# The second perceptron projection as seven half-size products per quarter, written by tokens

## The edit

The hidden width is now taken in four quarters of 1024 columns. Each quarter has eight units of `mlp_w1`, then the product of the quarter's hidden values (512 tokens x 1024) with 1024 rows of `mlp_w2`. This product is divided into 2 x 2 blocks (256 tokens, 512 hidden columns, 512 outputs) and made by Strassen's scheme (Winograd's form) in seven block products instead of eight. The hidden values are the stationary operand and the weights move, so the result comes by tokens; `xT` is turned to tokens during the first quarter's input units, with the 32 transposes that stood at the end before. VectorE makes four sums of weight blocks in place and three sums of hidden values per tile, ScalarE makes the high parts of the product weights, GpSimd their low parts, in the same ring of four slots (two slots for one product). The high and low parts of the input units stay on GpSimd. Each product is added by VectorE to one or two blocks of `xT`, with the norm's factor. The last product is done by token tile, and the output is stored from `xT` in eight pieces. The mask table `gdn_levels` shares memory with the new buffers.

The diff, cut to its core:

```diff
+OPERANDS = {"A11": 0, "S3": 1, "A12": 2, "A22": 3, "S1": 4, "S2": 5, "S4": 6}
+PRODUCT = [("A11", "B11", "U", True), ("S1", "B11", "V", True), ("S2", "B11", "U", False), ("A22", "B11", "W", True),
+           ("S4", "B22", "V", False), ("S3", "B12", "U", False), ("A12", "B21", "W", True)]
+READS = [[("U", 0, 0, 1)], [("V", 1, 1, 1)], [("U", 0, 1, 1)], [("W", 1, 0, -1)],
+         [("V", 0, 1, 1)], [("U", 1, 0, 1), ("U", 1, 1, 1)], [("W", 0, 0, 1)]]
+SUMS = [("T1", "B11", "B12", "B11"), ("T2", "B11", "B22", "B11"), ("T4", "B11", "B11", "B21"), ("T3", "B12", "B22", "B12")]
+SUM_OF = {1: "T1", 2: "T2", 3: "T4", 5: "T3"}
+BLOCKS = {"B11": 0, "B12": 1, "B21": 2, "B22": 3}
+PER = IN_UNITS + 2 * PRODUCTS
...
+            load_in(0, range(RING))
+            load_in(0, (4, 5))
+            e.wait_ge(*V.at("nfss"))
+            load_block(0, "B11")
+            load_in(0, (6, 7))
+            load_block(0, "B12")
+            load_in(1, range(RING))
+            load_block(0, "B22")
+            load_block(0, "B21")
+            for q in range(1, QUARTERS):
+                e.wait_ge(*G.at(f"w_lo{q - 1}31"))
+                load_block(q, "B11")
+                e.wait_ge(*G.at(f"w_lo{q - 1}41"))
+                e.wait_ge(*V.at(f"T3{q - 1}1"))
+                load_block(q, "B22")
+                e.wait_ge(*G.at(f"w_lo{q - 1}51"))
+                load_block(q, "B12")
+                e.wait_ge(*G.at(f"w_lo{q - 1}61"))
+                load_block(q, "B21")
+                load_in(q, range(RING, IN_UNITS))
+                if q + 1 < QUARTERS:
+                    load_in(q + 1, range(RING))
...
+            def split_in(q, j):
+                n, s = q * IN_UNITS + j, in_slot(q, j)
+                x = raw[:, n % RING, :, :]
+                e.wait_ge(raw_full[n % RING], (total_units + n) // RING * 16 + 16)
+                e.wait_ge(*slot_used(PER * q + j - RING))
+                e.tensor_scalar(wh[:, s, :, :], x, 1.0, 1.0, ALU.mult, ALU.mult).then_inc(*G.done(f"f_hi{q}{j}"))
+                e.wait_ge(*G.at(f"f_hi{q}{j}"))
+                for k0 in (0, KT // 2):
+                    low = e.tensor_tensor(wl[:, s, k0:k0 + KT // 2, :], x[:, k0:k0 + KT // 2, :],
+                                          wh[:, s, k0:k0 + KT // 2, :].bitcast(F32), ALU.subtract)
+                low.then_inc(*G.done(f"f_lo{q}{j}"))
+            def weights_low(q, i, h):
+                s = product_slot(q, i, h)
+                e.wait_ge(*AC.at(f"w_hi{q}{i}{h}"))
+                e.tensor_tensor(flat(wl[:, s, :, :]), block_half(PRODUCT[i][1], h), flat(wh[:, s, :, :]).bitcast(F32),
+                                ALU.subtract).then_inc(*G.done(f"w_lo{q}{i}{h}"))
+            for q in range(QUARTERS):
+                for j in range(IN_UNITS):
+                    split_in(q, j)
+                    if j >= 5:
+                        weights_low(q, (j - 5) // 2, (j - 5) % 2)
+                weights_low(q, 1, 1)
+                for i in range(2, PRODUCTS):
+                    for h in range(2):
+                        weights_low(q, i, h)
...
+            def token_out(k):
+                e.wait_ge(*PE.at(f"x_turned{k}"))
+                e.activation(xT[:, k, :], ob[k % 2][:, :], ACT.Copy).then_inc(*AC.done(f"x_tokens{k}"))
+            def relu(q, j):
+                e.wait_ge(*PE.at(f"fi{q}{j}"))
+                if q or j >= 6:
+                    e.wait_ge(*V.at(f"y_lo{q if j >= 6 else q - 1}{j + 4 if j < 4 else j + 2 if j < 6 else j - 2}"))
+                e.activation(y_pair(j), acc[j % 2][:, :].rearrange("p (a n) -> p a n", a=2), ACT.Relu)\
+                 .then_inc(*AC.done(f"y_relu{q}{j}"))
+            def combos_high(q, j):
+                e.wait_ge(*V.at(f"y_sum{q}{j}"))
+                src, dst = ((ykeep[:, j, 0:2, :], ych[:, 0:2, j, :]) if j < 4 else
+                            (ygroup[j % 2][:, :, :], ych[:, 2:7, j - 4, :]))
+                e.activation(dst, src, ACT.Copy).then_inc(*AC.done(f"y_hi{q}{j}"))
+            def weights_high(q, i, h):
+                of = PRODUCT[i][1]
+                e.wait_ge(*(V.at(f"{SUM_OF[i]}{q}{h}") if i in SUM_OF else (block_in[of], 16 * q + 16)))
+                e.wait_ge(*slot_used(PER * q + IN_UNITS + 2 * i + h - RING))
+                e.activation(flat(wh[:, product_slot(q, i, h), :, :]), block_half(of, h), ACT.Copy)\
+                 .then_inc(*AC.done(f"w_hi{q}{i}{h}"))
+            for q in range(QUARTERS):
+                for j in range(IN_UNITS):
+                    if q == 0:
+                        token_out(j)
+                    relu(q, j)
+                    combos_high(q, j)
+                    if j >= 4:
+                        weights_high(q, (j - 4) // 2, (j - 4) % 2)
+                for i in range(PRODUCTS - 2):
+                    for h in range(2):
+                        weights_high(q, i + 2, h)
         @block.tensor
         def _(e):
@@ -2365,37 +2464,86 @@
             out_flat("xa_out", V.at("x_lo2"), 4, late=(3, V.at("x_lo3")))
...
+            def product_free(q, i):
+                chain = PRODUCT[i][2]
+                before = [n for n in range(i) if PRODUCT[n][2] == chain]
+                if before or q:
+                    n = before[-1] if before else max(n for n in range(PRODUCTS) if PRODUCT[n][2] == chain)
+                    return V.at(f"x_read{q if before else q - 1}{n}")
+                return {"U": AC.at(f"x_tokens{KT - 1}"), "V": V.at("nfroot"), "W": V.at("nfroot")}[chain]
+            def product_block(q, i, k, t):
+                of, _, chain, start = PRODUCT[i]
+                s, c = product_slot(q, i, k // 2), OPERANDS[of]
+                high, low = (x[:, c, k, t * P:(t + 1) * P] for x in (ych, ycl))
+                bank, n = CHAIN[chain][t][:, :], 4 * (k % 2)
+                w, v = flat(wh[:, s, n:n + 4, :]), flat(wl[:, s, n:n + 4, :])
+                e.matmul(bank, high, w, start=(start and k == 0), stop=False, skip_group_check=True)
+                e.matmul(bank, low, w, start=False, stop=False, skip_group_check=True)
+                return e.matmul(bank, high, v, start=False, stop=(k == 3), skip_group_check=True)
+            def product_quarter(q, i):
+                e.wait_ge(*product_free(q, i))
+                by_token = q == QUARTERS - 1 and i == PRODUCTS - 1
+                for h in range(2):
+                    e.wait_ge(*G.at(f"w_lo{q}{i}{h}"))
+                    if by_token:
+                        continue
+                    for k in (2 * h, 2 * h + 1):
+                        if i == 0:
+                            e.wait_ge(*V.at(f"y_lo{q}{k}"))
+                        if i == 1:
+                            e.wait_ge(*V.at(f"y_lo{q}{4 + k}"))
+                        for t in range(2):
+                            last = product_block(q, i, k, t)
+                    last.then_inc(*PE.done(f"fp{q}{i}{h}"))
+                if by_token:
+                    for t in range(2):
+                        for k in range(4):
+                            last = product_block(q, i, k, t)
+                        last.then_inc(*PE.done(f"last{t}"))
+            order = [(0, 0), (0, 1)]
+            for k in range(KT):
+                order += [(1, k)] + ([(0, k + 2)] if k + 2 < KT else [])
+            for b, k in order:
+                in_block(0, b, k, b == 0)
+            for q in range(QUARTERS):
+                for j in range(IN_UNITS):
+                    if q or j >= 2:
+                        for k in range(KT):
+                            in_block(q, j, k)
+                    if q == 0 and j:
+                        if j == 2:
+                            e.wait_ge(*V.at("nfss"))
+                            columns(e, dg, 0, "first", "last", "nfcols")
+                        tokens_turned(j - 1)
+                        if j == IN_UNITS - 1:
+                            tokens_turned(j)
+                for i in range(PRODUCTS):
+                    product_quarter(q, i)
...
+            def squared(q, j):
+                o = y_pair(j)
+                e.wait_ge(*AC.at(f"y_relu{q}{j}"))
+                e.tensor_tensor(o, o, o, ALU.mult).then_inc(*V.done(f"y_raw{q}{j}"))
+            def combos(q, j):
+                e.wait_ge(*V.at(f"y_raw{q}{j}"))
+                if j < 4:
+                    e.tensor_tensor(ykeep[:, j, 1, :], ykeep[:, j, 0, :], ykeep[:, j, 2, :], ALU.subtract)\
+                     .then_inc(*V.done(f"y_sum{q}{j}"))
+                    return
+                g = ygroup[j % 2]
+                step(e, e.tensor_tensor(g[:, 2, :], ykeep[:, j - 4, 2, :], g[:, 1, :], ALU.add), V)
+                step(e, e.tensor_tensor(g[:, 3, :], g[:, 2, :], ykeep[:, j - 4, 0, :], ALU.subtract), V)
+                e.tensor_tensor(g[:, 4, :], g[:, 0, :], g[:, 3, :], ALU.subtract).then_inc(*V.done(f"y_sum{q}{j}"))
+            def combos_low(q, j):
+                e.wait_ge(*AC.at(f"y_hi{q}{j}"))
```

(132 more changed lines are left out.)

## The computation

```python
hm = rms_norm(x, norm_mlp) @ mlp_w1              # [512, 1024] @ [1024, 4096]
x = x + jnp.square(jax.nn.relu(hm)) @ mlp_w2     # [512, 4096] @ [4096, 1024]
return x
```

## Baseline

| what | value |
|---|---|
| median of 3 timed launches | 1789.66 us (1789.11 to 1792.14) |
| span of the profiled launch | 1786.1 us |
| TensorE matmul busy | 1751.6 us (98%), 9182 matmuls |
| TensorE weight load busy | 1466.1 us (82%) |
| VectorE busy | 935.4 us (52%) |
| ScalarE busy | 474.9 us (27%) |
| GpSimd busy | 1101.4 us (62%) |
| chain that ended last | TensorE 91%, VectorE 6%, rest 3% |

### Profiler output for the unedited kernel

How to read it: one execution, slowest core, us unless ns; L and a number is a source line. 1 busy time by engine, 2 the same in 40 slices (tenths; PEclk the granted TensorE clock), 3 DMA queues, 4 the chain that set the end, 5 groups by cost and what they waited for, 6 DMA issues and landing times.

```text
span 1786.1 us, 26166 instructions
## 1 busy us (share of the span) xinstructions
PE 1751.6 (98%) x9182; PEld 1466.1 (82%) x9182; DVE 935.4 (52%) x1537; ACT 474.9 (27%) x963; POOL 1101.4 (62%) x844
## 2 busy tenths in 40 slices
PE   6999999999999999999999999998999999999998
PEld 4888888888988888888888778886788778888887
DVE  4754727465455455554553698797466463213311
ACT  4121221211222223222321226644442522002200
POOL 3657555689754545554447658975055688667863
PEclk9999999999999999999999999999999999999999
DMA  9523222285423223322323332201032333333331
GB/s 353 175 86 95 76 82 76 83 323 165 141 85 87 76 68 93 91 78 67 90 77 95 95 88 59 72 18 43 1 118 59 90 99 98 102 94 94 94 101 52
DMA packets 282163, 176.00 MB, mean 99 GB/s; under 512 B 6064, under 2 KB 272624, under 8 KB 280816
## 3 DMA queue, kind: packets, MB, share of 16 engines
q1 hardware_dynamic: 275024, 151.01, 28.7%
q10 hardware_dynamic: 7072, 24.07, 3.7%
HBM read 172.31 MB, written 2.62 MB: 98 GB/s over the span
## 4 chain that ended last, share of the span: by engine, by line
PE 91%; DVE 6%; SPq 1%; DMA 1%; ACT 0%; issue 0%; ACTq 0%; DVEq 0%
PE acc L405 14%; PE acc L407 14%; PE acc L406 14%; PE ob L405 4%; PE ob L407 4%; PE ob L406 4%; PE acc L435 3%; PE acc L437 3%; PE acc L436 3%; PE sc L1710 2%; PE acc L453 2%; PE acc L454 2%; PE acc L455 2%; SPq L713 1%; PE sc L1615 1%; PE ob L1722 1%
## 5 line engine op out<-in xcount | busy, mean ns | idle before, releaser
L805 POOL TENSOR_TENSOR wl<-raw,wh 128x512 fp32r<-128x512 f32 x456 | 639.3, 1422 | 19.3
L802 POOL TENSOR_SCALAR wh<-raw 128x1024 fp32r<-128x1024 f32 (+1 forms) x232 | 272.6, 1175 | 567.3 <-PE acc L407 138.3
L405 PE MATMUL acc<-hh,wh 128*128 128x512 f32 x800 | 325.0, 406 | 1.4 <-ACT sq L1485 1.2
L407 PE MATMUL acc<-hh,wl 128*128 128x512 f32 x800 | 313.3, 392 | 0.0
L406 PE MATMUL acc<-hl,wh 128*128 128x512 f32 x800 | 312.7, 391 | 0.0
L405 PEld LDWEIGHTS acc<-hh,wh 128*128 128x128 f32 x800 | 151.1, 189 | 35.7 <-issue 2.7
L407 PEld LDWEIGHTS acc<-hh,wl 128*128 128x128 f32 x800 | 150.7, 188 | 32.8
L406 PEld LDWEIGHTS acc<-hl,wh 128*128 128x128 f32 x800 | 151.1, 189 | 32.1 <-issue 2.4
L405 PE MATMUL ob<-Yh,wh 128*128 128x512 f32 x256 | 100.6, 393 | 0.0
L407 PE MATMUL ob<-Yh,wl 128*128 128x512 f32 x256 | 99.8, 390 | 0.0
L406 PE MATMUL ob<-Yl,wh 128*128 128x512 f32 x256 | 99.7, 390 | 0.0
(11 more groups left out here) (575 smaller groups left out, 3706.3 us busy)
## 6 DMA issues: line engine op xcount, KB each, us to landing
raw<-in_att_w_in SPq DMA_DIRECT2D x64, 512.0 KB, 3.9
raw<-in_mlp_w SPq DMA_DIRECT2D x64, 512.0 KB, 3.8
raw<-in_ret_w_in SPq DMA_DIRECT2D x48, 512.0 KB, 3.7
ada_w<-in_ada_w ACTq DMA_DIRECT2D x8, 1536.0 KB, 7.2
raw<-in_w_in SPq DMA_DIRECT2D x23, 512.0 KB, 3.6
ada_w<-in_ada_w SPq DMA_DIRECT2D x16, 512.0 KB, 9.1
raw<-in_ret_w_out SPq DMA_DIRECT2D x16, 512.0 KB, 4.1
raw<-in_att_w_out SPq DMA_DIRECT2D x16, 512.0 KB, 4.0
```

The source lines that it names most:

```text
L405: e.matmul(bank[:, :], wh[:, s, k, :], rhs_high(k), start=(start and k == 0), stop=False)
L407: last = e.matmul(bank[:, :], wl[:, s, k, :], rhs_high(k), start=False, stop=(stop and k == k1 - 1))
L802: e.tensor_scalar(wh[:, s, 0:k1, :], raw[:, s, 0:k1, :], 1.0, 1.0, ALU.mult, ALU.mult).then_inc(high_done, 1)
L805: low = e.tensor_tensor(wl[:, s, k0:k0 + KT // 2, :], raw[:, s, k0:k0 + KT // 2, :], wh[:, s, k0:k0 + KT // 2, :].bitcast(F32), ALU.subtract)
```

## Timing with the edit

Run time went up by 4.4%.

The changed kernel takes 1868.22 us (median, 1867.55 to 1871.09), the kernel before 1790.89 us beside it (median of four launches, three of them those of the table ahead): ratio 1.044, 95% interval 1.0423 to 1.0457, so about 77 us slower. The span grew from 1786.1 to 1865.9 us.

The account below looks back on a forecast made before the run. TensorE was taken to bound this part, with serial operand preparation stalling it: a quarter takes about 100 us instead of 81, 4 x 19 = 76 lost, 21.5 gained, near +52 with the first quarter's prefilled ring; 1842 us, range 1815 to 1872.

Parts of the forecast that it names:

- The main cause: GpSimd's queue: the first product's low part, waiting for ScalarE's high part, stands ahead of input unit 6's split.
- about 8.5 us stall at unit 6 and 1.5 at unit 7: TensorE's predicted waits at input units 6 and 7 of a quarter, for splits late in GpSimd's queue.
- 14 us from unit 4's relu to unit 6's split: Serial chain before unit 6: 7 us with handovers, plus 2.9 and 4.1, against 5.4 us of TensorE cover.
- the chain up to the high part: Relu, square, previous low, three sums, wide high copy and ScalarE's weight high part: 7 us with handovers.
- the low part: GpSimd's low part of a 1024-wide slot of product weights, put at 2 x 1.448 = 2.9 us.
- the split: GpSimd's whole split of an input unit, put at 4.1 us.
- A quarter takes about 100 us instead of 81: Each quarter of the hidden width, with TensorE's waits added to its 81 us of matmuls; 4 x 19 = 76 lost.
- The products' waits: Products 1 to 3 wait for in-place block sums, later halves for GpSimd's 2.9 us pace: another 9 us or so.
- near +52 with the prefilled ring of the first quarter: Net forecast: 76 us lost, 21.5 gained, with the first quarter's ring already filled, near +52 us.
- The 32 turning transposes stay, only earlier: TensorE's transposes of tokens keep their number and only move earlier; no size of their own was given.
- The saving: Second projection goes from 768 matmuls to 672; 96 less are worth 21.5 us, all on the path.

## Looking back

### Why the prediction was right, and where it missed

- The forecast was slower, 1842 us with 1815 to 1872; measured was 1868.22, near the upper end, 77 us over the kernel before instead of 52. The main cause was named: GpSimd works its queue in order, and there a low part of product weights that waits for a long chain on ScalarE and VectorE stands ahead of the split of an input unit. In the trace TensorE waited 51.0 us for the splits of units 6 and 7, in eight waits, and with the eight splits of each quarter put ahead of the low parts, nothing else changed, the kernel took 1825.07 us, 43.2 us less.
- TensorE's waits were put at "about 8.5 us stall at unit 6 and 1.5 at unit 7" in a quarter; they are 7.81 and 0.55 to 1.50 us in the second to fourth quarter. Of the sum behind this, 14 us from unit 4's relu to unit 6's split, 13.2 were measured (second quarter), but the pieces were off both ways: the chain up to the high part took 5.4 us instead of 7, the low part 2.34 instead of 2.9, and the split 5.3 instead of 4.1, with VectorE at work beside it.
- "A quarter takes about 100 us instead of 81": from unit 6 to unit 6 it is 100.5 and 100.4 us. That the total came out is in part luck. The products' waits were put at some 9 us a quarter and are about 4.5 (2.63, 0.30 and 1.46 in the second quarter); most of the rest is a thing that the prediction left out, the half clock behind each long wait: after 7.81 us of standing the granted clock was 0.50 and matmuls came 0.43 us apart instead of 0.227. All over the perceptron this is 15.8 us.
- The step that failed is "near +52 with the prefilled ring of the first quarter", the first quarter as the cheap one. It was the dear one. There ScalarE's relu of a unit stands behind its copy of turned tokens, which TensorE turns only after the next unit, so every relu is one unit late, and with GpSimd's order on top TensorE stood 11.99, 12.79 and 7.12 us at unit 6, unit 7 and the first product. With the relu put ahead of the copy alone the kernel took 1838.60 us, 29.6 us less than the changed kernel and close to the 1842 that was forecast. "The 32 turning transposes stay, only earlier" counted their work, which is small, and not the place of their copies in a queue.
- The saving, put at 21.5 us, is there: 96 matmuls at 0.227 us are 21.8 (the 0.224 of the prediction came from a count of 669 that holds 12 small matmuls). With both queues put right (the splits ahead of the low parts, the relu ahead of the copy of turned tokens), the next relu also ahead of the high copy of the hidden sums, and the four weight sums of each quarter left out, TensorE's gaps (18.9 us more than before), the half clock (6.0) and the saved matmuls (-21.8) add up to +3.1 us, and the span is 2.2 us longer than before.
- The two orders are not all. With both put right the kernel still took 1816.33 us, 1.56% over the kernel before; with the next relu ahead as well it took 1807.53, and without the weight sums 1789.10. So the weight sums cost 18.4 us there (their work and the chain sum, high part, low part). Of the last 19.2 us of waits 18.4 stand at the second product and end with GpSimd's low part of its weights, 2.2 us or more after its hidden values were there. Two things hold that low part back, and no run separates them: ScalarE makes the weights' high part behind its high copy of the hidden sums, though the weights are there before, and in the loop ahead of it a 0.42 us sum of VectorE takes 2.62 us beside a low part of GpSimd. Neither moving the high part ahead nor narrower low parts was tried.

### What to carry to other kernels

Before engines' shares are added up, walk each in-order queue and ask what the item ahead of the urgent one waits for. Here GpSimd was busy 262 of 441 us and yet late, since an item not needed for another 11 us or so (two input units) stood ahead of one needed at once. A queue item that waits for another engine's next piece of work, as the copy of turned tokens did, delays everything behind it by that piece and couples two engines; put it behind the work that the next piece needs. And a saving of 6% of a stage's matmuls has to be held against the cover that one unit of matmuls gives, 5.4 us here: the chain of 13.2 us with that cover left a wait of 7.81 us, as much as 34 saved matmuls at 0.227 us, and cost again in clock. When a wait is over several operands, look which came last before naming the cause: here it was the weights' low part in every run, not the hidden values that were made last.

### What the runs showed of the hardware

- A VectorE sum with both inputs in SBUF that is issued during a GpSimd subtraction stands until that one ends: 2.62 us for 128x256 beside a low part of 2.75 us, 0.42 us alone. With GpSimd's 1024-wide low parts in one instruction the square of 128x512 took up to 2.51 us against 0.69 us alone; before, beside 512-wide ones, the longest seen was 1.78 us. The Trainium skill, page "SBUF — State Buffer", section "SBUF: two separate sides", says that a VectorE instruction with two SBUF inputs and a GpSimd instruction that reads SBUF hold a shared pair of ports one at a time, each for the whole instruction, and that the other blocks fully. The trace agrees: the 2.62 us sum ended 0.3 us after the low part did.
- The additions to `xT` from PSUM took 0.75 us each, 128x512, with GpSimd busy or not.
- After waits of 7.8 and 12.0 us the granted clock was 0.50 (the level of 1.2 GHz) for the next 5.3 and 4.0 us of matmuls, and a wait of 2.63 us was followed by 3.4 us of it (seven distances of 0.43 us); waits of 1.3 us, at four input units of the first quarter, were not followed by it.
